# Gate and up projections: seven half-size products per pair of tiles in place of eight, from the fifth pair on

### What is the reference?

```python
h = rms_norm(x, norm_ffn_pre[i])
ff = (jax.nn.silu(h @ w_ffn_gate[i]) * (h @ w_ffn_up[i])) @ w_ffn_down[i]
x = x + rms_norm(ff, norm_ffn_post[i])
...
f_gate, f_up = jnp.split(h @ w_ffn_in[l], 2, axis=-1)
x = x + rms_norm_2((jax.nn.silu(f_gate) * f_up) @ w_ffn_out[l], g_ffn_post_2[l])
```

### Which lines change?

Pairs 5 to 22 of each stage are computed by Strassen's scheme in Winograd's form on 2 x 2 blocks: the weights' blocks are gate and up (columns) by the first and the second half of the 1024 input features, the activations' blocks are the halves of the features by the halves of the tokens. There are seven products of 4 blocks x 3 = 12 matmuls of 256 columns each, 84 for a pair. The seven activation operands are formed once a stage, with the norm's factor in them (VectorE), and split. Of the weight factors three are blocks as they are and four are sums, which GpSimd forms two pairs ahead; ScalarE and VectorE split each factor by itself (128 x 512), one pair ahead. ScalarE copies four partial results out of PSUM, VectorE and GpSimd add the pieces. From the ninth pair on the gated result is kept in the place of the input and is split at the end of the stage, alongside the down projection. The loops over the pairs are written out. Some tensors lie elsewhere.

```diff
+PLAIN = 4
+SEVENS = KF - PLAIN
+A_NOW = 8
+PRODUCTS = 7
+P_GATE, P_GATE2, P_ALL, P_UP, P_COLUMN, P_MORE, P_UP2 = range(PRODUCTS)
+PIECES = {P_GATE: 0, P_ALL: 1, P_UP: 2, P_COLUMN: 3}
+PIECE_NEEDED = {P_ALL: 1, P_COLUMN: 2, P_MORE: 3, P_UP2: 4}
+OPERANDS = [P_GATE, P_GATE2, P_MORE, P_UP, P_COLUMN, P_ALL, P_UP2]
+SUMS = {P_UP: 1, P_ALL: 2, P_COLUMN: 3, P_MORE: 4}
...
-        a_hi = ar("a_hi", 0, [KF, S], F32R)
-        a_lo = ar("a_lo", 44, [KF, S], F32R)
+        a_hi0 = ar("a_hi0", 0, [A_NOW, S], F32R)
+        a_lo0 = ar("a_lo0", 16, [A_NOW, S], F32R)
+        a_val = sb("a_val", 64, [KF - A_NOW, S])
+        a_hi1 = ar("a_hi1", 60, [KF - A_NOW, S], F32R)
+        a_lo1 = sb("a_lo1", 64, [KF - A_NOW, S], F32R)
+        half_val = ar("half_val", 32, [PRODUCTS, KD // 2, HALF])
+        half_lo = ar("half_lo", 32, [PRODUCTS, KD // 2, HALF], F32R)
+        half_hi = ar("half_hi", 60, [PRODUCTS, KD // 2, HALF], F32R)
+        late_first = ar("late_first", 84, [KD // 2, HALF])
+        parts = sb("parts", 108, [4, HALF])
+        y_down = ar("y_down", 32, [KD, S])
...
+        def factor(c, v, i, of):
+            w = of[(c.base["gu"]["U"] + i // 4) % 2]
+            return w[:, i % 4 * 4 * P:(i % 4 + 1) * 4 * P]
+        def raw_quarter(c, v, i):
+            return raw[(c.base["gu"]["U"] + v) % 2][:, i * 4 * P:(i + 1) * 4 * P]
+        def factor_value(c, v, i):
+            if i in (P_GATE, P_GATE2, P_UP2):
+                return raw_quarter(c, v, {P_GATE: 0, P_GATE2: 1, P_UP2: 3}[i])
+            return {P_UP: res[:, 2, :], P_ALL: res[:, 3, :], P_COLUMN: raw_quarter(c, v, 2), P_MORE: rstd[:, 1, :]}[i]
+        def chain_bank(v):
+            return bank[4 + v % 2]
+        def mixed_bank(v):
+            return bank[6 + v % 2]
+        def gate2_bank(c, v):
+            return bank[(c.base["gu"]["T"] + v % 2) % 4]
+        def a_parts(k):
+            if k < A_NOW:
+                return a_hi0[:, k, :], a_lo0[:, k, :]
+            return a_hi1[:, k - A_NOW, :], a_lo1[:, k - A_NOW, :]
...
+                pe.wait_ge(half_split, PRODUCTS * (c.layer + 1))
+                for v in range(PLAIN, KF):
+                    seven_products(c, v)
+            def seven_products(c, v):
+                st = "gu"
+                into = {P_GATE2: gate2_bank(c, v), P_UP: mixed_bank(v), P_MORE: mixed_bank(v)}
+                pe.wait_ge(tile_free, c.at("T", st, 2 * (v - 2) + 2))
+                for i in range(PRODUCTS):
+                    if i == P_UP2:
+                        pe.wait_ge(lo_ready, c.at("U", st, v + 1))
+                    else:
+                        pe.wait_ge(factor_ready, sevens(c, v, i + 1, 6))
+                    if i in PIECE_NEEDED:
+                        pe.wait_ge(piece_taken, sevens(c, v, PIECE_NEEDED[i], 4))
+                    ps = into.get(i, chain_bank(v))[:, 0:HALF]
+                    wh, wl = factor(c, v, i, w_hi), factor(c, v, i, w_lo)
+                    for k in range(KD // 2):
+                        b = slice(k * P, k * P + P)
+                        opens, on = k == 0 and i in (P_GATE, P_GATE2, P_UP), i not in (P_GATE, P_GATE2, P_UP)
+                        nc.tensor.matmul(ps, wh[:, b], half_hi[:, i, k, :], start=opens, stop=False, skip_group_check=on)
+                        nc.tensor.matmul(ps, wh[:, b], half_lo[:, i, k, :], start=False, stop=False, skip_group_check=on)
+                        mm = nc.tensor.matmul(ps, wl[:, b], half_hi[:, i, k, :], start=False, stop=k == KD // 2 - 1, skip_group_check=on)
+                    if i == P_UP2:
+                        mm.then_inc(tile_done, 2)
+                    else:
+                        mm.then_inc(product_done, 1)
...
+                def gated_hi(v):
+                    act.wait_ge(gated, c.at("G", st, v + 1))
+                    src = res[:, v % 2, :] if v < A_NOW else a_val[:, v - A_NOW, :]
+                    nc.scalar.activation(a_parts(v)[0], src, ACT.Copy).then_inc(res_hi, 1)
+                def round_factor(v, i):
+                    if i in SUMS:
+                        act.wait_ge(sum_ready, sevens(c, v, SUMS[i], 4))
+                    else:
+                        act.wait_ge(raw_ready[(u0 + v) % 2], c.raw(u0 + v))
+                    ins = nc.scalar.activation(factor(c, v, i, w_hi), factor_value(c, v, i), ACT.Copy)
+                    ins.then_inc(hi_ready if i == P_UP2 else factor_hi, 1)
+                def down_unit(u):
+                    v = u0 + KF + u
+                    act.wait_ge(raw_ready[v % 2], c.raw(v))
+                    nc.scalar.activation(w_hi[v % 2][:, :], raw[v % 2][:, :], ACT.Copy).then_inc(hi_ready, 1)
+                def silu(v):
+                    nc.scalar.activation(sg[:, v % 2, :], sg[:, v % 2, :], ACT.Silu).then_inc(act_took, 1)
+                gated_hi(0)
+                gated_hi(1)
+                for n, i in enumerate(OPERANDS):
+                    act.wait_ge(half_ready, PRODUCTS * c.layer + n + 1)
+                    nc.scalar.activation(half_hi[:, i, :, :], half_val[:, i, :, :], ACT.Copy).then_inc(half_rounded, 1)
+                for v in range(2, PLAIN):
+                    act.wait_ge(tile_free, c.at("T", st, 2 * v + 1))
+                    silu(v)
+                    gated_hi(v)
+                    act.wait_ge(tile_done, c.at("T", st, 2 * v + 2))
+                    if v >= PLAIN - 2:
+                        for i in (range(4), range(4, PRODUCTS))[v - (PLAIN - 2)]:
+                            round_factor(PLAIN, i)
+                for v in range(PLAIN, KF):
+                    for i in range(PRODUCTS):
+                        if i == P_UP2:
+                            act.wait_ge(tile_done, c.at("T", st, 2 * v + 2))
+                        else:
+                            act.wait_ge(product_done, sevens(c, v, i + 1, 6))
+                        if i in PIECES:
+                            if v > PLAIN and i == P_GATE:
+                                act.wait_ge(gate_ready, sevens(c, v, 0, 1))
+                            if v > PLAIN and i == P_UP:
+                                act.wait_ge(up_ready, sevens(c, v, 0, 1))
+                            if v > PLAIN and i == P_COLUMN:
+                                act.wait_ge(gated, c.at("G", st, v))
+                            ps = mixed_bank(v) if i == P_UP else chain_bank(v)
+                            nc.scalar.activation(parts[:, PIECES[i], :], ps[:, 0:HALF], ACT.Copy).then_inc(piece_taken, 1)
+                        if v + 1 < KF:
+                            round_factor(v + 1, i)
+                        elif i == P_UP:
+                            down_unit(0)
+                        if i == P_ALL and PLAIN <= v - 1 < A_NOW:
+                            gated_hi(v - 1)
+                        if i == P_MORE:
+                            act.wait_ge(gate_ready, sevens(c, v, 1, 1))
+                            silu(v)
+                down_unit(1)
+                for v in range(A_NOW, KF):
+                    gated_hi(v)
...
+                def normed_half(dst, first, half):
+                    g = (vv if c.base is BASE1 else cc)
+                    for k in range(KD // 2):
+                        ins = nc.vector.scalar_tensor_tensor(out=dst[:, k, :], in0=x[:, first + k, cols(half)], scalar=g("ffn_pre", first + k),
+                                                             in1=rstd[:, 0, cols(half)], op0=ALU.mult, op1=ALU.mult)
+                    return ins
+                def flat(i):
+                    return half_val[:, i, :, :]
+                def mix_halves():
+                    n = PRODUCTS * c.layer
+                    dve.wait_ge(half_ready, n + 3)
+                    nc.vector.tensor_tensor(flat(P_UP), flat(P_GATE), late_first[:, :, :], ALU.subtract).then_inc(half_ready, 1)
+                    nc.vector.tensor_tensor(flat(P_COLUMN), flat(P_MORE), late_first[:, :, :], ALU.subtract).then_inc(half_ready, 1)
+                    dve.wait_ge(half_ready, n + 4)
+                    nc.vector.scalar_tensor_tensor(out=flat(P_ALL), in0=flat(P_UP), scalar=-1.0, in1=flat(P_MORE),
+                                                   op0=ALU.mult, op1=ALU.subtract).then_inc(half_ready, 1)
+                    dve.wait_ge(half_ready, n + 6)
+                    nc.vector.scalar_tensor_tensor(out=flat(P_UP2), in0=flat(P_ALL), scalar=-1.0, in1=flat(P_GATE2),
+                                                   op0=ALU.mult, op1=ALU.subtract).then_inc(half_ready, 1)
+                def half_low(n):
+                    i = OPERANDS[n]
+                    dve.wait_ge(half_rounded, PRODUCTS * c.layer + n + 1)
+                    nc.vector.tensor_tensor(half_lo[:, i, :, :], flat(i), half_hi[:, i, :, :].bitcast(F32), ALU.subtract).then_inc(half_split, 1)
+                def factor_low(v, i):
+                    if i == P_UP2:
+                        dve.wait_ge(hi_ready, c.at("U", st, v + 1))
+                    else:
```

(151 more changed lines are left out.)

### What does the profiler show before the change?

The page is one execution under the profiler, slowest core; times in us unless marked ns, Lnnn a source line. Parts: engine busy times, 40 slices in busy tenths (PEclk is TensorE's granted clock), DMA queues, the critical chain, the costliest instruction groups (busy, mean ns, idle before and its releaser), DMA issues.

```text
span 2734.2 us, 36201 instructions
## 1 busy us (share of the span) xinstructions
PE 2672.3 (98%) x14060; PEld 2215.2 (81%) x14060; DVE 1416.1 (52%) x2111; ACT 1127.4 (41%) x1785; POOL 515.3 (19%) x514
## 2 busy tenths in 40 slices
PE   8999999999999999999999999999999999999997
PEld 6887778988888988777898888897787688888886
DVE  6666544543324765754353332466688536534323
ACT  6446533422324644654342232463634535522221
POOL 5125002211102312400131110241001012311101
PEclk9999999999999999999999999999999999999999
DMA  4321123123232232111322223222232222122232
GB/s 149 123 93 40 47 77 122 64 92 106 94 108 93 80 122 93 47 55 65 111 73 99 101 92 108 93 93 93 77 123 78 77 93 78 63 92 92 101 104 87
DMA packets 37506, 245.84 MB, mean 90 GB/s; under 512 B 4608, under 2 KB 5632, under 8 KB 8448
## 3 DMA queue, kind: packets, MB, share of 16 engines
q1 hardware_dynamic: 33632, 239.09, 25.6%
q10 hardware_dynamic: 3744, 4.94, 0.5%
HBM read 241.91 MB, written 2.10 MB: 89 GB/s over the span
## 4 chain that ended last, share of the span: by engine, by line
PE 56%; DVE 2%; ACT 2%; issue 1%; POOL 0%; ACTq 0%; DVEq 0%
PE bank L610 17%; PE bank L612 16%; PE bank L611 16%; PE bank L843 1%; PE bank L892 1%; PE bank L707 1%; PE bank L818 1%; ACT w_hi L1223 1%; PE bank L1113 0%; PE bank L870 0%; PE bank L903 0%; PE bank L878 0%; DVE sg L1898 0%; PE bank L880 0%; PE bank L879 0%
## 5 line engine op out<-in xcount | busy, mean ns | idle before, releaser
L610 PE MATMUL bank<-h_hi,w_hi 128*128 128x512 f32 (+1 forms) x1992 | 772.1, 388 | 3.2 <-DVE ob_lo L2152 1.3
L612 PE MATMUL bank<-h_hi,w_lo 128*128 128x512 f32 (+1 forms) x1992 | 763.1, 383 | 0.0
L611 PE MATMUL bank<-h_lo,w_hi 128*128 128x512 f32 (+1 forms) x1992 | 762.9, 383 | 0.0
L1786 DVE TENSOR_TENSOR w_lo<-raw,w_hi 128x2048 fp32r<-128x2048 f32 x130 | 301.0, 2317 | 334.2 <-ACT w_hi L1223 333.8
L610 PEld LDWEIGHTS bank<-h_hi,w_hi 128*128 128x128 f32 x1992 | 375.1, 188 | 85.5 <-issue 11.8
L612 PEld LDWEIGHTS bank<-h_hi,w_lo 128*128 128x128 f32 x1992 | 375.0, 188 | 74.2
L611 PEld LDWEIGHTS bank<-h_lo,w_hi 128*128 128x128 f32 x1992 | 375.3, 188 | 70.1
L1223 ACT ACTIVATE w_hi<-raw 128x2048 fp32r<-128x2048 f32 x151 | 288.1, 1910 | 242.3 <-PE bank L612 233.3
L1798 DVE TENSOR_TENSOR w_lo<-raw,w_hi 128x2048 fp32r<-128x2048 f32 x60 | 137.6, 2293 | 156.1 <-ACT w_hi L1466 156.1
L2492 POOL TENSOR_TENSOR a_lo<-res,a_hi 128x512 f32 x66 | 91.1, 1382 | 614.3 <-ACT a_hi L1462 564.1
L610 PE MATMUL bank<-a_hi,w_hi 128*128 128x512 f32 x528 | 205.4, 389 | 0.0
(11 more groups left out here) (469 smaller groups left out, 4829.5 us busy)
## 6 DMA issues: line engine op xcount, KB each, us to landing
raw<-in_stream SPq DMA_DIRECT2D x226, 1024.0 KB, 4.8
x<-in_xT SPq DMA_DIRECT2D x4, 512.0 KB, 8.7
out_T<-x ACTq DMA_DIRECT2D x8, 256.0 KB, 2.1
p_f<-in_pT ACTq DMA_DIRECT2D x2, 512.0 KB, 3.8
memf<-in_memT ACTq DMA_DIRECT2D x1, 1024.0 KB, 5.6
cst_sb<-in_cst ACTq DMA_DIRECT2D x1, 409.0 KB, 7.3
pos_i<-in_pos ACTq DMA_DIRECT2D x1, 258.0 KB, 6.1
g_in<-in_gains ACTq DMA_DIRECT2D x3, 4.0 KB, 3.9
```

The lines of the kernel that those rows point to most:

```text
L610: nc.tensor.matmul(ps, wh, xh, start=start, stop=False)
L611: nc.tensor.matmul(ps, wh, xl, start=False, stop=False)
L612: return nc.tensor.matmul(ps, wl, xh, start=False, stop=stop)
L1786: nc.vector.tensor_tensor(lo[:, :], raw[v % 2][:, :], hi[:, :].bitcast(F32), ALU.subtract).then_inc(lo_ready, 1)
```

### How long did it take before?

| | before |
|---|---|
| median of three runs | 2735.69 us |
| the profiled execution, its span | 2734.23 us, 2734.2 us |
| TensorE busy (share of the span) | 2672.3 us (98%) |
| VectorE busy | 1416.1 us (52%) |
| ScalarE busy | 1127.4 us (41%) |
| GpSimd busy | 515.3 us (19%) |
| TensorE's granted clock, in tenths, all 40 slices | 9 |
| stage gu of the first layer from its third pair on, 20 pairs | 217.6 us |

### Did it help?

Slower: a run takes 0.51% more time than it did.

| | before | after |
|---|---|---|
| median | 2734.96 us (4 runs, 2730.59 to 2736.1) | 2748.32 us (4 runs, 2745.84 to 2750.18) |
| ratio to before | | 1.0051, 95% interval 1.0038 to 1.0063 |
| span of the profiled execution | 2734.2 us | 2744.1 us |
| TensorE busy | 2672.3 us | 2641.1 us |
| VectorE busy | 1416.1 us | 1794.1 us |

The kernel became slower by half a per cent. In the profiled executions the three stages account for it: together they take 741.7 us for 732.2, 9.5 us more, and the profiled spans differ by 9.9. The medians differ by 13.4 us; the profiled execution after the change was the shortest of its four, and no trace shows where the other 3 to 4 us lie.

What follows compares the result with a forecast made beforehand. TensorE was taken to set the gate and up stage's time, if it stays fed. From 2735.7 us, minus 44.6 for cheaper matmuls, plus 13 for engine exclusion, plus 9 for the start: 2713 us, range 2696 to 2738.

Steps and rivals of the forecast that it cites:

- Step 1: Gate and up pairs: 84 matmuls of 256 columns replace 48 of 512, 10.05 us for 10.88 a pair, 44.6 us less.
- Step 2: Running sevens: GpSimd and VectorE partly exclude each other, so 10.3 us a pair instead of 10.05, 13 us given back.
- Step 3: Start of the sevens: forming and splitting operands, late ScalarE roundings and first-piece copy cost 3 us a stage, 9 us.
- The rival named beforehand: Gate and up pairs: full GpSimd-VectorE exclusion, 12 or 10.9 us a pair, start 6 us a stage; 2768 us; slower 0.10.

### Why was the prediction wrong?

The kernel was forecast at 2713 us, a gain of 0.8%, and took 2748.3 us, 0.5% more than before.

**The cause.** In each of the three stages TensorE stops for 9.3 to 11.0 us before the first seven-product pair, 29.6 us in all, and 27.6 of these are there because VectorE and GpSimd hold each other up while both read SBUF. There the new work is densest: the activation operands are formed and split while GpSimd sums the first weight blocks and splits three operands. The numbers that show it: four VectorE splits of 128x1024 took 10.80 us beside GpSimd's three and 4.62 us when GpSimd only wrote zeros in their place; that edit alone brought the kernel from 2748.3 to 2727.8 us. With GpSimd's sums and additions made into fills as well, the stop vanished in two stages and was 2.0 us in the third, and the kernel took 2712.7 us. In the first stage VectorE's queue became 9.6 us shorter by it, and the stop had been 9.38 us. And VectorE alone did all seven splits in 8.03 us, less than the two engines together needed; that kernel took 2736.9 us. The Trainium skill, "SBUF — State Buffer", section "Who interferes with whom", says that a VectorE instruction with two SBUF inputs contends with a GpSimd instruction that reads SBUF, and not with one that only writes it. This case's traces agree in both halves: 10.80 us beside reads, 4.62 us beside fills.

**Step 1, the price of a matmul: right.** Half the columns were forecast at 120 ns a step instead of 227. In the running sevens 836 matmuls took 100.00 us, 119.6 ns each. At that price 54 pairs save the 44.6 us that were forecast.

**Step 2, the running sevens at 10.3 us a pair for 10.05, 13 us given back: near in sum, by luck.** The loss was forecast on all 54 pairs, since VectorE and GpSimd, if they took strict turns, would need 10.7 us a pair. Most pairs lost nothing. GpSimd's steps show the period: the first sum of a pair starts at 607.40 and at 617.41 us, 10.0 us apart, with TensorE never idle. The median VectorE split of a factor from the weight buffer did take 1.45 us and not 0.69, but those of two of the four sums took 0.68 us; each factor is prepared a pair ahead, and the delay is absorbed. VectorE was 97% busy, so hardly more would have been. Only the four pairs of each stage that also have GpSimd split a gated result take 10.78 us (575.84 to 586.62). That is 0.73 x 12 = 9 us, and it is the exclusion: with GpSimd's other reads gone three such pairs took 10.07 us each.

**Step 3, the start at 3 us a stage, 9 us: this is the step that failed.** It counted the order of ScalarE's work (the last factors of the fifth pair are rounded late, and the copy of its first piece waits behind them), and that hole is real: 3.25 us in a stage with GpSimd's reads gone. But the exclusion of the two engines, which the prediction had read off two GpSimd differences that took 4.47 us beside one of VectorE, and used for the running sevens, was not applied to the start, where there is no pair's lead to absorb it and where every VectorE instruction stands in front of TensorE. Measured: 29.6 us of first stops, and 23.8 us by which the 54 pairs of sevens exceed 54 x 10.05 us. Nine of these are the pairs above; some 15 lie in the fifth pairs and close behind them: 18 matmuls at the granted clock of 0.50 after the stop cost 3.80 - 18 x 0.12 = 1.6 us in the first stage, and a second hole of 1.5 to 1.8 us follows in each; the rest is in smaller waits. So the start costs about 15 us a stage, 45 us for the forecast 9. Not all of it is the exclusion: with GpSimd's reads gone the three stages took 707.3 us, which is 19.7 us more than the 732.2 us before less 44.6 (2.0 us of first stop, 9.8 us of holes before the third product, the rest low clock behind them and small waits), 6.6 us a stage. So the term was too small even for ScalarE's order and the low clock, and the exclusion added some 8 us a stage to it.

The sum by measured terms: 44.6 gained; 29.6 + 23.8 = 53.4 lost; 8.8 us more, where the three stages of the profiled execution took 9.5 us more. The 0.7 us lies in the work ahead of the sevens, more than half of it in the third stage, and I did not trace it. The medians differ by 13.4 us, and the 3 to 4 us beyond the stages stay open.

**The rival named beforehand** (full exclusion, 2768 us) had the right cause in the wrong place. It put 12 us on each pair with the extra split and 10.9 us on each of the others, 19.7 us a stage over 10.05 us a pair, where the first took 10.78 us and most of the others 10.0: 3 us a stage. It put 6 us on the start, which cost 15.

That the start decides between loss and gain is borne out by the kernel whose sevens begin two pairs later, with GpSimd's first sums moved behind its splits and VectorE's splits in twos: with nothing left out it took 2715.3 us, 0.7% under before. Of its 33 us under the changed kernel some 4 come from having two pairs a stage with the extra split instead of four.

### What carries over to other kernels?

When work moves to GpSimd to relieve VectorE, look at what both read: if both take their operands from SBUF, add up their times as if they were one engine in every stretch where nobody has a lead. That is an upper bound: the four splits alone (4.6 us) and three of GpSimd's at their shortest (7.2 us) make 11.8 us, and took 10.8; in the running pairs the sum was 10.7 us, and they took 10.0. Price the first round of a pipelined scheme by itself, from the order of each queue up to the first instruction that TensorE waits for; a steady state at the limit of TensorE says nothing of it. A setup that does not fit under the work in front of it is better spread over more of the old work, even if that gives up part of the gain: two pairs less of sevens gave up 1.7 us of gain a stage, and the first stage still became 10.3 us shorter (235.7 for 246.0 us).

### What did the runs show of the hardware?

- Two engines together can be slower than one: seven splits of 128x1024 took 8.03 us on VectorE alone and 10.80 us when GpSimd took three of them.
- The blocking runs in both directions: the three GpSimd splits took 9.03 us, where one took as little as 2.40 us (the shortest of the nine), and four VectorE splits beside them took 10.80 us for 4.62.
- A `scalar_tensor_tensor` with two inputs in SBUF is held up like a `tensor_tensor`: four of 128x256 took 5.05 us beside GpSimd's sums and 1.66 us once these were done.
- GpSimd that only writes does not hold VectorE up: three fills of 128x1024 in 2.74 us, beside splits that took 1.22 us each.
- A stop of 9.4 us left TensorE at a granted clock of 0.50, and the next 18 matmuls of 256 columns started 0.21 us apart in place of 0.12. Behind a stop of 3.25 us the granted clock was 0.50 in one stage and 1.00 in another.
